# The first attention tile's scores and divisions placed between thirds of the last two gate products

### Which function is being tuned?

```python
for l in range(DEPTH):
    h = rms_norm(xp, g_norm[l])
    a_q, a_k, a_v, i_q, i_k, i_w, b_q, b_k, b_v, m_q, gate = project(h, w_in[l], pos_p)
    mk, mv = memory_kv(mem_prompt, g_mem[l], w_mem_kv[l])
    o_a = dsa_prompt(a_q, i_q, i_w, a_k, a_v, i_k)          # top_k of 256 keys per query, 8 heads
    o_b = swa_prompt(b_q, b_k, b_v, sink[l])                # window 128, 4 heads, sinks
    o_m = memory_attend(m_q, mk, mv)                        # 256 memory rows, 4 heads
    xp = xp + mix_out(o_a, o_b, o_m, gate, w_out[l])
    ...

def mix_out(o_a, o_b, o_m, gate, w_out_l):
    y = jnp.concatenate([o_a, o_b, o_m], axis=-1) * jax.nn.silu(gate)
    return jnp.einsum('btm,md->btd', y, w_out_l)
```

### Which lines change?

The four items of tile 0 (B, M and the two of A) get their scores between thirds of gate products 6 and 7, in this order: GATE 6 third 0, QK 0, third 1, QK 1, DIVIDE 0, third 2, QK 2, DIVIDE 1; GATE 7 third 0, QK 3, DIVIDE 2, third 1, DIVIDE 3, EXTRA, third 2. They use the two turn banks, one for each half of the heads, and not the score buffers. The A items' probabilities go to a buffer of their own in `work`, since `hT` is still read. The search has 3 steps after each of gate products 0 to 4 and one after product 5 (before: 3, 2, 2, 3, 2, 2, 2). The first half of tile 0's gates is loaded after gate product 6 is taken, and the second half after all gates are stored. The first probability product waits until both last SiLU passes are done. The cut diff:

```diff
--- before.py
+++ after.py
@@ -83,7 +83,7 @@
...
-    return [("QK", i, j) for j in range(2 * chunks_of(i) if ITEMS[i][1] == "A" else 1)]
+    return [("QK", i, j) for j in range(2 * chunks_of(i) if ITEMS[i][1] == "A" and ITEMS[i][0] else 1)]
...
@@ -93,7 +93,7 @@
...
-    return ITEMS[i][1] != "A" or j % chunks_of(i) == chunks_of(i) - 1
+    return ITEMS[i][1] != "A" or ITEMS[i][0] == 0 or j % chunks_of(i) == chunks_of(i) - 1
...
@@ -110,16 +110,13 @@
...
-    at, early = [[] for _ in range(last[len(ITEMS) - 1] + 1)], []
-    for i in range(1, len(ITEMS)):
+    at = [[] for _ in range(last[len(ITEMS) - 1] + 1)]
+    for i in range(FIRST_ITEMS, len(ITEMS)):
         units, before = score_steps(i), buffer_of(i)[1]
-        if before is None and first[i] < 2:
-            early += units
-            continue
         low = 0 if before is None else last[before] + 1
...
             at[max(low, first[i] - 1 - len(units) + n)].append(unit)
-    return early, at
+    return at
...
@@ -166,13 +163,11 @@
...
-    steps, waiting, mixes = [("DIVIDE", 0)] + early + [("EXTRA",)], [], []
+    steps, waiting, mixes = [], [], []
     for b, groups in enumerate(plan):
...
         for i, g in groups:
-            if ITEMS[i][0] == 0 and g == 0 and i:
-                steps.append(("DIVIDE", i))
             steps.append(("PT", i, g))
...
@@ -205,7 +200,7 @@
...
     at = same.index(i)
-    return at % 2, same[at - 2] if at >= 2 else None
+    return at % 2, same[at - 2] if at >= 2 and (ITEMS[i][1] != "A" or at >= 4) else None
...
@@ -237,12 +232,13 @@
...
     for f in range(KD):
-        if f == KD - 1:
-            steps += [("QK", 0, 0)]
-        steps.append(("GATE", f))
+        between = {KD - 2: [[("QK", 0, 0)], [("QK", 1, 0), ("DIVIDE", 0)], [("QK", 2, 0), ("DIVIDE", 1)]],
+                   KD - 1: [[("QK", 3, 0), ("DIVIDE", 2)], [("DIVIDE", 3), ("EXTRA",)], []]}.get(f, [[]] * 3)
+        for c in range(3):
+            steps += [("GATE", f, c)] + between[c]
         if f == 0:
             steps.append(("QUERIES_T", SMP))
-        steps += [("COUNT",)] * min(3 if f in (0, 3) else 2, SEARCH_STEPS - steps.count(("COUNT",)))
+        steps += [("COUNT",)] * min(3, SEARCH_STEPS - steps.count(("COUNT",)))
     assert steps.count(("COUNT",)) == SEARCH_STEPS
...
@@ -257,10 +253,14 @@
...
     for s in steps:
-        if s[0] in ("MEM", "KEYS", "INDEX", "QUERIES", "GATE", "QK", "OUT", "EXTRA"):
+        first_qk = s[0] == "QK" and s[1] < FIRST_ITEMS
+        if s[0] in ("MEM", "KEYS", "INDEX", "QUERIES", "QK", "OUT") and not first_qk:
             score[s] = u
             u += 1
-        for q in range({"NORM": 2, "CACHE": 1, "MEM_T": 1, "KEYS_T": 2, "QUERIES_T": 2, "PT": 1
+        if s[0] == "GATE" and s[2] == 0:
+            score[s[:2]] = u
+            u += 1
+        for q in range({"NORM": 2, "CACHE": 1, "MEM_T": 1, "KEYS_T": 2, "QUERIES_T": 2, "PT": 1, "EXTRA": 2, "QK": 2 * first_qk
                         }.get(s[0], 0)):
...
@@ -498,7 +500,17 @@
...
             b, is_a = buffer_of(i)[0], ITEMS[i][1] == "A"
+            if i < FIRST_ITEMS and is_a:
+                return first_prob_a[b], top[b + 2], neg_top[b + 2]
             return (prob_a if is_a else prob_bm)[b], top[b + 2 * is_a], neg_top[b + 2 * is_a]
+
+        def head_start(i, head):
+
+            return head * (256 if ITEMS[i][1] != "A" else 1056 if i >= FIRST_ITEMS else P)
+
+        def first_banks(step):
+
+            return [turn_ps[turn_use(step, u) % 2].rearrange("p k n -> p (k n)") for u in range(2)]
...
@@ -754,20 +775,23 @@
...
                             w_out_load(0)
+                        if f == KD - 2:
+                            gates_stored(KD // 2)
+                            sp.wait_ge(act_counted, SEARCH_STEPS)
+                            gate_load(0, slice(0, 4))
...
                         if t < 2:
-
-                            for b in range(2):
-                                sp.wait_ge(gate_stored[b], 16 * sum(gate_stores(f) for f in range(b, KD, 2)))
+                            gates_stored(KD)
                         else:
...
                             sp.wait_ge(mixed_a, t - 1)
+                        if t == 0:
+                            gate_load(0, slice(4, KD))
                         for tile, rows in x_parts(t, layer):
                             sp.dma_start(tile, rows).then_inc(x_loaded[t % 2], 16)
-                        sp.dma_start(gate_sb[t % 2][:, :, 0:ROWS[t]],
-                                     gate_dram[:, :, t * P:t * P + ROWS[t]].rearrange("f p n -> p f n")
-                                     ).then_inc(gate_loaded[t % 2], 16)
+                        if t:
+                            gate_load(t, slice(0, KD))
...
@@ -918,22 +942,23 @@
...
                         elif kind == "GATE":
-                            f = step[1]
-                            if f == 0:
+                            f, c = step[1:]
+                            if f == c == 0:
                                 pe.wait_ge(gate_w0_loaded, 16)
-                            else:
+                            elif c == 0:
                                 for b in range(1 if f < 4 else 2):
                                     pe.wait_ge(w_loaded[b], 16 * (3 if layer and b == 0 else 2))
-                            score_buffer(step)
+                            if c == 0:
+                                score_buffer(step[:2])
...
                             at = P * (f % 4)
-                            w = w_slot[f // 4][:, :, at:at + P] if f else gate_w0
-                            for c, o in enumerate(gate_banks(f)):
-                                for k in range(KD):
-                                    last = nc.tensor.matmul(o, w[:, k, :], hT_v[:, k, THIRD * c:THIRD * (c + 1)],
-                                                            start=(k == 0), stop=(k == KD - 1))
-                            last.then_inc(score_full, 1)
+                            w, o = w_slot[f // 4][:, :, at:at + P] if f else gate_w0, gate_banks(f)[c]
+                            for k in range(KD):
+                                last = nc.tensor.matmul(o, w[:, k, :], hT_v[:, k, THIRD * c:THIRD * (c + 1)],
+                                                        start=(k == 0), stop=(k == KD - 1))
+                            if c == 2:
+                                last.then_inc(score_full, 1)
                         elif kind == "KEYS_T":
...
@@ -963,22 +988,40 @@
...
-                            out = score_buffer(step)
-                            for h in range(A_HEADS):
-                                g, j = h // 4, h % 4
-                                last = nc.tensor.matmul(out[0:DEC, 512 * g + DEC * j:512 * g + DEC * (j + 1)],
-                                                        aqT[HD * g:HD * (g + 1), j, SEQ:NTOK],
-                                                        akT[HD * g:HD * (g + 1), SEQ + PAST:SEQ + PAST + DEC],
-                                                        start=True, stop=True)
-                            last.then_inc(score_full, 1)
+                            banks = first_banks(step)
+                            for q in range(2):
+                                turn_taken(pe, ("QK", FIRST_ITEMS - 1, 0), q)
+                            for j in range(4):
+                                for g in range(A_KV):
+                                    last = nc.tensor.matmul(banks[g][0:DEC, DEC * j:DEC * (j + 1)],
+                                                            aqT[HD * g:HD * (g + 1), j, SEQ:NTOK],
+                                                            akT[HD * g:HD * (g + 1), SEQ + PAST:SEQ + PAST + DEC],
+                                                            start=True, stop=True)
+                                    if j == 3:
+                                        last.then_inc(turn_full, 1)
+                        elif kind == "QK" and step[1] < FIRST_ITEMS:
+
+                            i = step[1]
+                            what, g = ITEMS[i][1:]
+                            banks = first_banks(step)
+                            for q in range(2):
+                                turn_taken(pe, ("QUERIES_T", SMP) if i == 0 else ("QK", i - 1, 0), q)
+                            for pair in range(2):
+                                for u in range(2):
+                                    rows = slice(HD * u, HD * (u + 1))
+                                    w = N_MEM if what == "M" else P
+                                    k = (akT[rows, 0:P] if what == "A" else bkT[rows, 0:P] if what == "B" else
+                                         mkT[rows, 0, pair, :])
+                                    q = (aqT[rows, 2 * g + pair, 0:P] if what == "A" else
+                                         (bqT if what == "B" else mqT)[rows, pair, 0:P])
+                                    last = nc.tensor.matmul(banks[u][:, w * pair:w * (pair + 1)], q, k,
```

(68 more changed lines are left out.)

### What did one profiled run look like?

One profiled execution on the slowest core, in us unless ns is written; L12 is line 12 of the kernel. 1 busy time (PEld: TensorE's weight loads), 2 busy tenths in 40 slices (PEclk: granted clock), 3 DMA queues, 4 the chain that ended last, 5 costly groups with the idle time before them and its releaser, 6 DMA issues. The chain is left out here.

```text
span 1546.8 us, 19741 instructions
## 1 busy us (share of the span) xinstructions
PE 1389.0 (90%) x6364; PEld 777.9 (50%) x6364; DVE 932.7 (60%) x2699; ACT 661.5 (43%) x1667; POOL 155.4 (10%) x190
## 2 busy tenths in 40 slices
PE   7998799999969989998899888999997998999981
PEld 3544356566644445554544444666664544555550
DVE  2435636887655567867234455488875566777643
ACT  1222526776543334444112243477565343444332
POOL 1100013410000000000010001133000000000003
PEclk9998999999979999999899998999998899999996
DMA  7101410033041111113241005003134021111106
GB/s 224 37 25 26 157 47 1 8 129 97 29 125 56 60 55 55 53 52 117 89 132 36 26 19 166 28 1 118 34 97 137 20 89 57 55 56 55 31 9 255
DMA packets 90650, 110.70 MB, mean 72 GB/s; under 512 B 24032, under 2 KB 62656, under 8 KB 90560
## 3 DMA queue, kind: packets, MB, share of 16 engines
q1 hardware_dynamic: 90560, 109.54, 22.7%
HBM read 83.86 MB, written 25.76 MB: 71 GB/s over the span
## 5 line engine op out<-in xcount | busy, mean ns | idle before, releaser
L853 PE MATMUL score_ps<-w_slot,hT 128*128 128x512 f32 (+2 forms) x960 | 364.0, 538 | 7.6 <-ACT prob_bm L1172 7.6
L853 PEld LDWEIGHTS score_ps<-w_slot,hT 128*128 128x128 f32 x960 | 185.8, 196 | 174.2 <-issue 168.4
L853 PE MATMUL score_ps<-w_slot,work 128*128 128x512 f32 x512 | 230.9, 605 | 14.2 <-issue 14.2
L1370 DVE TENSOR_SCALAR_CACHE_REDUCE work<-bias,trial 128x384 f32<-128x384 f32 (+3 forms) x256 | 225.9, 883 | 6.9
L1086 ACT ACTIVATE work<-bias,neg_trial 128x768 bf16<-128x768 f32 (+2 forms) x192 | 198.4, 1043 | 66.9 <-DVE neg_trial L1366 66.9
L1238 ACT COPY work<-turn_ps 128x512 f32<-128x512 f32 (+1 forms) x102 | 57.8, 574 | 266.0 <-PE turn_ps L838 265.2
L853 PEld LDWEIGHTS score_ps<-w_slot,work 128*128 128x128 f32 x512 | 96.2, 193 | 135.6 <-issue 135.3
L934 PE MATMUL score_ps<-hT,w_slot 128*128 128x352 f32 x448 | 135.2, 460 | 1.4 <-ACT gate_raw L1202 1.4
L1218 ACT ACTIVATE hT<-hT,neg_top 128x128 f32<-128x128 f32 (+8 forms) x144 | 116.5, 811 | 16.4 <-DVE neg_top L1495 16.3
L1272 POOL TENSOR_TENSOR work<-work,norm_sb 128x512 f32<-128x512 f32 (+1 forms) x32 | 37.4, 1168 | 831.6 <-DMA norm_sb<-norm_scratch 831.6
L988 PE MATMUL score_ps<-akT,query_mem 64*128 64x512 f32 (+4 forms) x448 | 102.4, 546 | 9.6 <-DVE top L1504 4.8
(11 more groups left out here) (187 smaller groups left out, 1816.4 us busy)
## 6 DMA issues: line engine op xcount, KB each, us to landing
w_slot<-in_w_in_dram SPq DMA_DIRECT2D x8, 2048.0 KB, 9.7
work<-gate_scratch SPq DMA_DIRECT2D x16, 512.0 KB, 5.0
x_scratch<-gate_raw SPq DMA_DIRECT2D x16, 512.0 KB, 3.6
gate_raw<-in_x_prompt_dram SPq DMA_DIRECT2D x14, 512.0 KB, 3.8
norm_sb<-norm_scratch SPq DMA_DIRECT2D x56, 128.0 KB, 2.9
gate_raw<-x_scratch SPq DMA_DIRECT2D x14, 512.0 KB, 3.5
gate_scratch<-gate_raw SPq DMA_DIRECT2D x16, 264.0 KB, 3.2
gate_scratch<-gate_raw SPq DMA_DIRECT2D x8, 528.0 KB, 2.7
```

Source lines behind the costliest of these rows:

```text
L853: last = nc.tensor.matmul(out[:, 0:cols], lhs(k), w[:, k, 0:cols], start=(k == 0), stop=(k == KD - 1))
L1370: linked(nc.vector.tensor_scalar(tie_a[0:ROWS[t], 0:NKEYS[t]], scored(c), value[0:ROWS[t], c:c + 1], None, ALU.is_ge, ALU.add, accum_out=c ...
```

### How long did it take before?

| | us |
|---|---|
| median of 3 runs | 1550.59 |
| lowest and highest | 1548.93, 1554.07 |
| span of the profiled execution | 1546.8 |
| TensorE matmul busy in it | 1389.0 (90%) |
| VectorE busy | 932.7 (60%) |
| ScalarE busy | 661.5 (43%) |
| GpSimd busy | 155.4 (10%) |

### Did it help?

Faster: a run takes 1.6% less time than it did.

| | before | changed |
|---|---|---|
| median, us | 1549.76 | 1524.62 |
| lowest and highest, us | 1542.86, 1554.07 | 1523.54, 1526.46 |
| span of the profiled execution, us | 1546.8 | 1521.9 |
| TensorE matmul busy | 1389.0 (90%) | 1380.0 (91%) |

The ratio is 0.9842, 95% interval 0.982 to 0.9864: about 25 us less.

What follows compares the result with a forecast made beforehand. TensorE was taken to bound up to the last gate product, then a chain through all engines. 16.2 us won less 8.2 paid gave 8 a layer, 16 over two layers, so 1535 us, range 1523 to 1546.

Steps and rivals of the forecast that it cites:

- What bounds the change's place: Around the change, TensorE sets the time until the last gate product ends; after it a chain through all engines does.
- What the move takes away: Between last gate product and first output product, 35.2 us shrink to an estimated 19, so 16.2 us go per layer.
- The work left behind the products: Turns, probability products and tile 1's first scores after the last gate product: some 13 us of TensorE work, 19 with hand-overs.
- What the place costs: Up to the end of the last gate product, stall, low clock and moved work make each layer 8.2 us dearer.
- the low clock behind the stall: After TensorE's 4.4 us stall at item 1's dots, the low clock costs perhaps 1.5 us again.
- The four moved groups of dots: Four short score and dot groups under the last two gate products: some 3.7 us of TensorE work that only moves.
- The sum: Per layer, 16.2 us won less 8.2 us paid gives net 8 us, 16 us over two layers.
- The strongest way to slower: Stall lowers the clock for remaining products, attention starts no faster than in 30 us: 5.2 won, 13 paid per layer, about 1566.
- Its ScalarE part: ScalarE's SiLU pass, table loads and first exponentials follow the last product in a row, keeping attention's start at 30 us or more.

### Why was the prediction right, and where its sizes were off?

**Main cause.** The kernel takes 25 us less (1549.76 to 1524.62) because the scores, exponentials and divisions of tile 0 now run beside the last two gate products and not between the products and the attention. With the new banks, buffers, loads and denser search kept, but this work put back behind the last product in its old order, the kernel took 1553.82 us (ratio 1.0021 to before, 0.9999 to 1.0043). With the denser search alone on the kernel before it took 1548.01 (0.9998). Nothing of the gain is theirs by themselves, though late scores in the new banks also wait there, 1.77 and twice 1.21 us. A part of the gain, 8.8 us, is also had without the move, by an order of ScalarE's work that the move brings with it: the exponentials of items 1 to 3 ahead of the first copy of turned probabilities. With that order and the scores still late the kernel took 1540.31 us in the old buffers and 1538.15 in the new banks, so 13.5 to 15.7 us need the place.

**What bounds the change's place: right.** It was said that TensorE sets the time up to the end of the last gate product, and a chain through all engines behind it. In the first layer TensorE was busy for 115.3 of the 116.0 us of the products. The chain took 35.3 us, of which TensorE was busy 22.2, at a mean granted clock of 0.71. Now it takes 12.4 us with TensorE busy 11.7 at a clock of 1.00.

**What the move takes away: right in kind, too small.** The work left behind the products was put at 13 us of TensorE work with hand-overs up to 19 us. It took 12.4. So 22.9 us went, not 16.2. The 6 us of hand-overs did not come: with items 0 to 3 divided in advance, TensorE had turns, dots or probability products to do at nearly every moment, and its granted clock was 1.00.

**What was missed in it: ScalarE's order.** The prediction took the old chain as one block. A part of that chain was a queueing fault. Before, ScalarE stood before its first copy of turned probabilities (4.77 us in the first layer, 4.74 in the second) with the exponentials of items 1 to 3 behind that copy. Its timeline in the kernel before:

```profile
430.50 0.58 ACT L1238 COPY work<-turn_ps 128x512 f32<-128x512 f32 x1 [4.77 <-PE turn_ps L838]
431.10 1.28 ACT L1227 ACT_TABLE_LOAD   x1
432.40 0.51 ACT L1227 ACTIVATE prob_bm<-prob_bm,neg_top 128x256 f32<-128x256 f32 x1
```

With these alone put ahead of the copy in the kernel before, and everything else as it was, it took 1540.31 us (ratio 0.9953, 0.9935 to 0.9971), 5.3 us a layer by the trace, where the change gives 12.2. The change takes this for itself, since exponentials beside the products must come before the copy.

**What the place costs: right in kind, a little too small.** Item 1's dots (its score products) were said to find the turn banks full for 4.4 us, until the search lets VectorE read item 0. They waited 5.13 us. 1.5 us were allowed for the low clock behind the stall. The dots took 2.08 us where they took 1.14 before, and the third behind them 6.75 where a third took 4.90, together 2.8 us. The products end 10.6 us later in the layer than before, not 8.2. What the term held beside the stall came out by luck. The four moved groups of dots were put at 3.7 us and take 3.0 at the high clock (1.14, 0.71, 0.71 and 0.44), and 1.4 us of item 0's dots and a wait were taken off, though those dots still stand between the products and only the wait of 0.7 us went. Both ways the difference is 2.3 us. The stall is real lost time: with items 1 to 3 one third later the wait was 0.32 us, the third 5.00, and the kernel took 1515.13 us, 9.5 less than the change.

**The sum.** 16.2 - 8.2 = 8 us a layer were forecast, and 22.9 - 10.6 = 12.3 came, 24 to 25 us for both. Both terms were mis-sized low, the first by 6.7 us and the second by 2.4. The time lies near the low end of the range, 1523 to 1546. The first fell short by what was left behind the products: hand-overs took 0.7 us and not 6, and the work 11.7 and not 13. ScalarE's order is no part of that miss, as its 5.3 us lie within the 35 us that the estimate started from.

**The strongest way to slower.** It was put at 1566 us. It needed the clock to stay low for the remaining products and the attention to start no faster than in 30 us. Neither happened. The next third ran in 5.00 us and the stretch was 12.4 us. Its ScalarE part, the SiLU pass, table loads and first exponentials in a row behind the last product, is shorter and off TensorE's path: one table load (436.32 us) and the exponentials of tile 1 still stand there, but TensorE turns tile 0's finished probabilities meanwhile.

**Table loads.** Around the hand-over ScalarE has five of them where it had three, since it goes from SiLU to exponentials and back once more. They cost TensorE no wait that the trace shows: from 409.26 us to the first output product at 446.81 its only wait is 0.68 us, for VectorE. Each load is 1.28 us, and four of the five (406.49, 415.26, 419.24 and 427.22 us in the first layer) stand ahead of the end of the last gate product. One of them stands ahead of a SiLU pass that waits for TensorE anyway, in ScalarE's timeline of the changed kernel:

```profile
415.26 1.28 ACT L1247 ACT_TABLE_LOAD   x1
418.05 0.82 ACT L1247 ACTIVATE gate_raw<-score_ps 128x352 f32<-128x352 f32 x2 [1.51 <-PE out_a_ps L958]
```

The Trainium skill, page "ScalarE: Activation LUTs", section "What ACT_TABLE_LOAD costs", gives about 1283 ns for the load and about 1380 ns of drain beside it, about 2.66 us for a switch to a different table set. The trace agrees on the load. It shows no such drain: in the run with the scores behind the last product the copy ended at 433.33, the load began at 433.35, and the exponential ran at 434.65, 1.3 us for the whole switch.

**What stays open.** With both halves of tile 0's gates loaded late the kernel took 1526.81 us, and its interval (0.9843 to 0.9881) overlaps the change's (0.982 to 0.9864), so the 2.2 us between the medians aren't told from nothing. Without the stall the two layers' stretches are 14.6 us shorter, but the spans of the profiled executions differ by 6.1. The traces show where most of the rest went: between the first layer's first output product and the second layer's first gate product TensorE was busy 560.1 us and not 555.5, at a mean granted clock of 0.96 and not 0.97, and behind the second layer's first output product 290.1 us and not 285.6, at 0.93 and not 0.94, with the same work in both kernels. Why the clock was lower there is not shown.

### What carries over to other kernels?

A chain of short steps through several engines was cheap here where TensorE's long work stood beside it, so try placing such a chain between pieces of that work; what is left behind it was enough here to keep TensorE busy (11.7 of 12.4 us). Before such a move, look for the head of an in-order queue that waits while ready work stands behind it: here one changed line was worth 5.3 us a layer, where the whole move gave 12.2. After it, check that each inserted step's input is there when TensorE reaches it: one third too early cost 5.1 us of stall and 2.8 us of low clock. And measure the whole kernel: of 14.6 us won in two stretches by mending that, 9.5 arrived in the medians.

### What did the runs show of the hardware?

A stall of 5.13 us amid dense products was followed by work at the lower level of TensorE's clock, 1.2 GHz: the eight records of dots took 2.08 us instead of 1.14, at a granted clock of 0.50, the third behind them 6.75 instead of 4.90, at 0.74, so partly at either level, and the next third 5.00, at 1.00. With items 1 to 3 one third later and a wait of 0.32 us ahead of the same dots there was none of it. So the stall cost half as much again as its idle time. With the gates loaded late, TensorE waited 1.94 us shortly ahead of the second layer's first output products, and these took 15.67 us at a granted clock of 0.89; in the first layer, with a wait of 0.96 us in the same place, the same work took 13.97 at 1.00. That is one execution.
